# The compression's first layer as fp32 matmuls, two 64-column strips side by side, in a hybrid attention and MLP block

## The diff under test

The 16 pieces of the compression's first layer are no longer split. TensorE multiplies them as they landed, in fp32: a piece holds four 128 x 256 blocks, and each is one matmul with 64 columns of windows as the stationary operand, the blocks taking turns between the upper and the lower half of the columns, in which even and odd blocks are summed apart (they are added later by the `fold` product, as the halves were before). The windows stay whole in one buffer, without high and low parts; GpSimd builds one quarter of them instead of three, VectorE three. The splits of the first three pieces of the output projection are made at items 10, 12 and 14.

```diff
-UNIT_CMP = len(ORDER)
-UNIT_OUT = UNIT_CMP + 16
+UNIT_OUT = len(ORDER)
...
-SPLIT_AT = {UNIT_CMP + u + HL: item for item, units in UNITS_AT.items() for u in units}
+CMP_UNIT_AT = {u: item for item, units in UNITS_AT.items() for u in units}
+SPLITS_AT = {10: 0, 12: 1, 14: 2}
+SPLIT_AT = {UNIT_OUT + u: item for item, u in SPLITS_AT.items()}
...
-    wanted = [(SPLIT_AT.get(n, 0), 0, ("w", n)) for n in range(UNIT_CMP, UNIT_OUT + HL)]
+    wanted = [(CMP_UNIT_AT[u], 0, ("cmp", u)) for u in range(16)] + [(SPLIT_AT[n], 2, ("w", n)) for n in range(UNIT_OUT, UNIT_OUT + HL)]
...
+            if before == "cmp":
+                sp.wait_ge(s.cmp_used, y + 1)
+            elif before == "ada" and y >= PE_FIRST:
...
-        sp.dma_start(s.slots[SLOT[i]], A.weights[x] if kind == "w" else A.ada[x]).then_inc(s.landed[LANDED[i]], 16)
+        sp.dma_start(s.slots[SLOT[i]], {"w": A.weights, "ada": A.ada, "cmp": A.cmp}[kind][x]).then_inc(s.landed[LANDED[i]], 16)
...
-        xb = sb(chunk(5), "windows", [P, WCOLS // 2])
+        pcT = sb(chunk(5), "cmp_probsT", [64, NSA, P])
         fqT, nqT = sb(chunk(6), "fqT", [P, 8, P]), sb(chunk(7), "nqT", [P, 8, P])
-        xb_hi, xb_lo = sb(chunk(8), "windows_hi", [P, WCOLS], F32R), sb(chunk(10), "windows_lo", [P, WCOLS], F32R)
+        wins = sb(chunk(8), "windows", [P, 2, WCOLS])
...
-            xv = xb[:, :].rearrange("p (l g n) -> p l g n", g=NG, n=CW)
+            xv = wins[:, kv, a * WCOLS // 2:(a + 1) * WCOLS // 2].rearrange("p (l g n) -> p l g n", g=NG, n=CW)
...
-            pool.wait_ge(xl, 2)
-            windows(nc.gpsimd, 0, 1, xb_set)
+            windows(nc.gpsimd, 0, 1, keys_second)
             pool.wait_ge(tabs_in, 16)
             pool.wait_ge(turned, TASK["nq", 1] + 1)
             rope_queries(0)
-            pool.wait_ge(xl, 4)
-            windows(nc.gpsimd, 1, 0, xb_set)
             rope_queries(1)
             rope_keys(2, 0)
-            pool.wait_ge(xl, 6)
-            windows(nc.gpsimd, 1, 1, xb_set)
             rope_keys(4, 1)
...
             def hidden_unit(u):
                 kv, v = divmod(u, 8)
-                n = UNIT_CMP + u
-                pe.wait_ge(s.w_lo_ready, n + 1)
                 if u == 0:
                     await_task(pe, 3)
                 if u == 8:
-                    pe.wait_ge(h_kept, 2)
-                pe.wait_ge(xl, 4 * kv + v // 2 + 1)
-                wh, wl = halves(s, n)
-                for e in range(2):
-                    c = slice((2 * v + e) * P, (2 * v + e + 1) * P)
-                    mm = three_products(nc, s.mb[1][:, :], xb_hi[:, c], xb_lo[:, c], wh[:, e, :], wl[:, e, :],
-                                        (v, e) == (0, 0), (v, e) == (7, 1))
-                mm.then_inc(s.unit_used, 1)
+                    pe.wait_ge(h_kept, 1)
+                if v % 4 == 0:
+                    pe.wait_ge(*((values_set, 2 + v // 2) if kv else (keys_second, 2) if v else (keys_first, 2)))
+                i = PLACE["cmp", u]
+                landed(pe, s, i)
+                for e in range(4):
+                    j, c = 64 * (e % 2), (4 * v + e) * 64
+                    mm = nc.tensor.matmul(s.mb[1][j:j + 64, 0:CMP_HID], wins[:, kv, c:c + 64],
+                                          s.slots[SLOT[i]][:, e * CMP_HID:(e + 1) * CMP_HID], start=v == 0 and e < 2, stop=v == 7 and e >= 2)
+                mm.then_inc(s.cmp_used, 1)
...
-            def windows_hi(kv, i):
-
-                if kv == 0 and i < 2:
-                    act.wait_ge(xb_first, 2)
-                else:
-                    act.wait_ge(xb_set, 2 * (2 * kv + i // 2))
-                if kv:
-                    act.wait_ge(s.unit_used, UNIT_CMP + 2 * i + 2)
-                c = slice(i * QUARTER, (i + 1) * QUARTER)
-                nc.scalar.activation(xb_hi[:, c], xb[:, (i % 2) * QUARTER:(i % 2 + 1) * QUARTER], ACT.Copy).then_inc(xh, 1)
-
             def hidden(kv):
-                act.wait_ge(s.unit_used, UNIT_CMP + 8 * kv + 8)
+                act.wait_ge(s.cmp_used, 8 * kv + 8)
                 if kv:
                     act.wait_ge(turned, TASK["hidden", 0] + 1)
-                for half in range(2):
-                    rows = slice(half * 64, (half + 1) * 64)
-                    nc.scalar.activation(both[rows, :], s.mb[1][rows, half * CMP_HID:(half + 1) * CMP_HID], ACT.Copy).then_inc(h_kept, 1)
+                nc.scalar.activation(both[:, :], s.mb[1][:, 0:CMP_HID], ACT.Copy).then_inc(h_kept, 1)
...
-                if i == 0:
-                    windows_hi(0, 2)
-                    windows_hi(0, 3)
-                if i in (3, 4):
-                    windows_hi(1, 2 * (i - 3))
-                    windows_hi(1, 2 * (i - 3) + 1)
...
-                for u in splits_at(i):
-                    split_hi(nc, act, s, UNIT_CMP + u)
+                if i in SPLITS_AT:
+                    split_hi(nc, act, s, UNIT_OUT + SPLITS_AT[i])
                 if i in KEPT_AT:
+                    act.wait_ge(keys_second, 2)
+                    act.wait_ge(values_set, 4)
...
-            def windows_lo(kv, i):
-                dve.wait_ge(xh, 4 * kv + i + 1)
-                c = slice(i * QUARTER, (i + 1) * QUARTER)
-                nc.vector.tensor_tensor(xb_lo[:, c], xb[:, (i % 2) * QUARTER:(i % 2 + 1) * QUARTER], xb_hi[:, c].bitcast(F32),
-                                        ALU.subtract).then_inc(xl, 1)
...
-            windows(nc.vector, 0, 0, xb_first)
-            windows_lo(0, 0)
-            windows_lo(0, 1)
+            windows(nc.vector, 0, 0, keys_first)
...
-                if i == 0:
-                    windows_lo(0, 2)
-                    windows_lo(0, 3)
-                if i in (3, 4):
-                    windows_lo(1, 2 * (i - 3))
-                    windows_lo(1, 2 * (i - 3) + 1)
+                if i in (1, 2):
+                    windows(nc.vector, 1, i - 1, values_set)
...
-                for u in splits_at(i):
-                    split_lo(nc, dve, s, UNIT_CMP + u)
+                if i in SPLITS_AT:
+                    split_lo(nc, dve, s, UNIT_OUT + SPLITS_AT[i])
```

More of the change, by code:

```diff
@@ L135, in weight_stream @@
     given = 0
-    for n in range(LATE_FROM, UNIT_CMP):
+    for n in range(LATE_FROM, UNIT_OUT):
         due = min(max(pieces * cost[n - LATE_FROM] // cost[-1] - (n - LATE_FROM + 1), given), len(left))
@@ L180 @@
 START_END = PLACE["w", UNIT_Z - 2] + 1
-GROW = PLACE["w", UNIT_CMP]
+GROW = PLACE["w", UNIT_OUT - 1] + 1
 LAST_IN = {LATE[c]: UNIT_UP + 8 * (c + 1) for c in LATE_CHUNKS}
@@ L191, in spent_at @@
         return GROUP_AT[(x - PE_FIRST) // 2] if x >= PE_FIRST else i / len(STREAM) - 1
-    if x < UNIT_CMP + AHEAD:
+    if kind == "cmp":
+        return CMP_UNIT_AT[x]
+    if x < UNIT_OUT:
         return i / len(STREAM) - 1
     if x < UNIT_OUT + HL:
-        return SPLIT_AT.get(x, 0)
+        return SPLIT_AT[x]
     return ITEMS + 4 + x - UNIT_OUT - HL
@@ L239, in behind, with front_behind @@
     return PLACE["w", n] + 1
+def front_behind(n):
+    return behind(n) if n < UNIT_OUT else GROW
 def load_limit(consumed):
@@ L317, in lay_out @@
         first = np.stack([narrow if unit == Z else blocks[unit[0]][unit[1]] for unit in ORDER], 0)
-        weights = np.concatenate([first] + cmp_units + [out, up, down], 0)
+        weights = np.concatenate([first, out, up, down], 0)
         late = own_first(ada[:, :, 2:6], e, 3).reshape(KT, P, 8, HALF)[:, :, 0:7].transpose(2, 0, 1, 3).reshape(7 * KT, P, PIECE)
@@ L328, in lay_out @@
                                     w["cmp_pe_v"][0], forget], 0), P - KT - 6 - 2 * CMP_LEN - 1)
-        per_half.append({"weights": weights, "ada": np.concatenate([ada1, late], 0),
+        per_half.append({"weights": weights, "cmp": np.concatenate(cmp_units, 0), "ada": np.concatenate([ada1, late], 0),
                          "rows": np.stack([rows1, rows2], 1)})
@@ L355, in load_pieces @@
             before, y = STREAM[BEFORE[i]]
-            if before == "ada" and y >= PE_FIRST:
+            if before == "cmp":
+                sp.wait_ge(s.cmp_used, y + 1)
+            elif before == "ada" and y >= PE_FIRST:
                 sp.wait_ge(s.columns_used, (y - PE_FIRST) // 2 + 1)
@@ L423, in vector_stream @@
             split_lo(nc, dve, s, x)
-        elif x < PE_FIRST:
+        elif kind == "ada" and x < PE_FIRST:
             accumulate(nc, dve, s, x)
@@ L709, in _ @@
             split_hi(nc, act, s, 1)
-            for n in range(UNIT_CMP):
+            for n in range(UNIT_OUT):
                 b, u = ORDER[n]
@@ L721, in _ @@
                     high(q)
-                split_hi(nc, act, s, n + AHEAD)
+                if n + AHEAD < UNIT_OUT:
+                    split_hi(nc, act, s, n + AHEAD)
                 if early and not whole:
@@ L938, in _ @@
             stream(3, behind(AHEAD - 1))
-            for n in range(UNIT_CMP):
+            for n in range(UNIT_OUT):
                 b, u = ORDER[n]
-                first, last = behind(n - 1 + AHEAD), behind(n + AHEAD)
```

(28 more changed lines are left out.)

## What the kernel has to compute

```python
def _compress(x, pe, w1, w2):                 # x: (1, 512, 2 groups, 128)
    n_cmp = (T - CMP_LEN) // CMP_STRIDE + 1   # 31 windows of 32 tokens, stride 16
    idx = np.arange(n_cmp)[:, None] * CMP_STRIDE + np.arange(CMP_LEN)[None, :]
    xb = x[:, idx] + pe[None, None, :, None, :]
    xb = xb.transpose(0, 1, 3, 2, 4).reshape(B, n_cmp, G, CMP_LEN * D)
    return jax.nn.silu(xb @ w1) @ w2          # w1: (32 * 128, 256), w2: (256, 128)
...
proj = h @ w_in                               # queries, keys, values, gates
o_fox = _fox_attention(fq, fk, fv, log_f)     # 8 heads
k_cmp, v_cmp = _rms_norm(_compress(kc, ...)), _compress(vc, ...)
o_nsa = _nsa_attention(nq, k_cmp, v_cmp, ksl, vsl, kw, vw, gates)   # 8 heads, 3 branches
x = x + gate1 * (concat(o_fox, o_nsa) @ w_out)
x = x + gate2 * (square(relu(h2 @ w_up)) @ w_down)
```

## Where the time went without the edit

| | us |
|---|---|
| median of 3 runs | 954.29 |
| lowest, highest | 942.78, 956.12 |
| the profiled execution | 948.96 |
| its span (core 7, the slowest) | 947.2 |
| spans of the other cores | 925.0 to 944.2 |

### Its profile

How to read it: one execution, slowest core, us unless ns; L and a number is a source line. 1 busy time by engine, 2 the same in 40 slices (tenths; PEclk the granted TensorE clock), 3 DMA queues, 4 the chain that set the end, 5 groups by cost and what they waited for, 6 DMA issues and landing times. The chain is left out here.

```text
span 947.2 us, 10984 instructions; the slowest of 8 cores (925.0 to 947.2 us)
## 1 busy us (share of the span) xinstructions
PE 872.1 (92%) x3930; PEld 676.2 (71%) x3930; DVE 766.5 (81%) x1051; ACT 498.0 (53%) x741; POOL 82.8 (9%) x63
## 2 busy tenths in 40 slices
PE   5877999799999999999788899998999999999997
PEld 4665777588888888787555567766677777777775
DVE  6878988888677777889688564788888888888887
ACT  5244232142524233443545545767777777777774
POOL 0000000000000000000297000010111111110000
PEclk9899999888888889999999999999999999999999
DMA  9999999999598999999643999897899899899991
GB/s 274 341 268 327 311 311 323 292 338 313 175 296 279 311 305 314 328 320 317 212 155 134 299 339 318 246 316 230 285 335 328 294 323 313 283 330 327 336 333 52
DMA packets 75319, 272.98 MB, mean 288 GB/s; under 512 B 8406, under 2 KB 9177, under 8 KB 74752
## 3 DMA queue, kind: packets, MB, share of 16 engines
q1 hardware_dynamic: 75168, 272.15, 88.4%
q0 software_dynamic: 96, 0.12, 0.0%
HBM read 271.59 MB, written 0.52 MB: 287 GB/s over the span
## 5 line engine op out<-in xcount | busy, mean ns | idle before, releaser
L376 ACT ACTIVATE w_hi<-w_raw 128x1024 fp32r<-128x1024 f32 x160 | 168.5, 1060 | 212.7 <-DMA w_raw<-in_weights 129.2
L382 DVE TENSOR_TENSOR w_lo<-w_raw,w_hi 128x1024 fp32r<-128x1024 f32 x160 | 207.8, 1307 | 75.9 <-ACT w_hi L376 74.0
L469 PE MATMUL product_bank<-w_hi,act_hi 128*128 128x512 f32 x384 | 159.7, 416 | 18.9 <-DVE w_lo L382 10.7
L392 DVE CUSTOM_DVE_ANT_0 w_raw<-w_raw,c_spread 128x1024 f32<-128x1024 f32 x145 | 172.8, 1219 | 4.4 <-DMA w_raw<-in_ada 4.2
L382 DVE TENSOR_TENSOR w_lo<-keys_values,w_hi 128x1024 fp32r<-128x1024 f32 x120 | 153.4, 1286 | 23.7 <-ACT w_hi L376 20.1
L470 PE MATMUL product_bank<-w_lo,act_hi 128*128 128x512 f32 x384 | 158.1, 412 | 0.0
L471 PE MATMUL product_bank<-w_hi,act_lo 128*128 128x512 f32 x384 | 157.9, 411 | 0.0
L376 ACT ACTIVATE w_hi<-keys_values 128x1024 fp32r<-128x1024 f32 x120 | 127.2, 1061 | 40.7 <-PE product_bank L471 40.6
L469 PE MATMUL product_bank<-w_hi,o_hi 128*128 128x512 f32 x320 | 134.4, 420 | 7.6 <-DVE w_lo L382 2.4
L471 PE MATMUL product_bank<-w_hi,o_lo 128*128 128x512 f32 x320 | 125.7, 393 | 0.0
L470 PE MATMUL product_bank<-w_lo,o_hi 128*128 128x512 f32 x320 | 125.1, 391 | 0.0
(11 more groups left out here) (257 smaller groups left out, 1141.2 us busy)
## 6 DMA issues: line engine op xcount, KB each, us to landing
w_raw<-in_weights SPq DMA_DIRECT2D x160, 512.0 KB, 6.8
w_raw<-in_ada SPq DMA_DIRECT2D x154, 512.0 KB, 6.9
keys_values<-in_weights SPq DMA_DIRECT2D x120, 512.0 KB, 7.2
late_place<-in_weights SPq DMA_DIRECT2D x45, 512.0 KB, 7.0
front_work<-in_ada SPq DMA_DIRECT2D x9, 512.0 KB, 8.9
keys_values<-in_ada SPq DMA_DIRECT2D x7, 512.0 KB, 8.9
keys_values<-in_x SPq DMA_DIRECT2D x3, 1024.0 KB, 10.5
act_slots<-in_ada SPq DMA_DIRECT2D x6, 512.0 KB, 19.9
```

Source lines behind the costliest of these rows:

```text
L376: nc.scalar.activation(s.w_hi[:, n % HL], s.slots[SLOT[i]], ACT.Copy).then_inc(s.w_hi_ready, 1)
L382: nc.vector.tensor_tensor(s.w_lo[:, n % HL], s.slots[SLOT[i]], s.w_hi[:, n % HL].bitcast(F32), ALU.subtract).then_inc(s.w_lo_ready, 1)
L392: nc.vector.tensor_tensor_reduce(s.slots[SLOT[i]], s.slots[SLOT[i]], s.c_bc[:, (a % 2) * PIECE:(a % 2 + 1) * PIECE], 1.0, 0.0, ALU.mult, A ...
L469: nc.tensor.matmul(out, a_hi, b_hi, start=start, stop=False)
```

## Measured

The kernel now needs 2.7% less time.

| | before | after |
|---|---|---|
| median | 952.73 us (4 runs) | 936.48 us (4 runs) |
| lowest, highest | 942.78, 956.12 | 921.86, 959.77 |
| ratio, with its 95% interval | | 0.9727 [0.9656, 0.9797] |
| mean of the eight spans in the profiled execution | 934.2 us | 912.7 us |
| median span of cores 0 to 3, of cores 4 to 7 | 929.7, 938.5 | 911.2, 914.7 |

The kernel is faster by 2.7%. Two of the four runs after had one half of the chip at a lower clock and took 951.0 and 959.8 us; the ratio leaves such runs out, the median does not, so that the medians differ by 16 us and the ratio stands for about 26.

A forecast was written before the change was run, and what follows sets the result against it. Up to item 7 of attention neither TensorE nor DMA alone was taken to bound the kernel; GpSimd set a floor. Savings of about 6, 10 and perhaps 3 us were summed as 18, 954 to 936 us, 8 in 10 between 921 and 947.

The forecast's parts named there:

- the phases behind: Behind the attention stretch up to item 7: they should keep their length, since pieces still needed fit in idle DMA time.
- TensorE saves about 6 us: Compression's first layer in the attention phase: 96 fp32r matmuls, 21 to some 25 us, become 16 units of 17 us.
- the waits 10 us: TensorE up to item 7: waits of 6.6 us for low parts and 3.7 us for a ScalarE copy go.
- 3 us for VectorE's queue: VectorE's queue behind items 6 to 8 of the attention phase: perhaps 3 us more saved.
- The new unit: Eight records of fp32 matmuls on TensorE, strips side by side: 1.0 to 1.2 us each, 17 us for 16.
- GpSimd as a floor: GpSimd's last rotary step before item 7: chain ends 12 to 16 us earlier, so item 7 gains up to about 20 us.
- The way to the other side: Ring holds unsplit pieces, later pieces come late; with strips not overlapping, 1.7 us a unit, phase gives all back: 957 us.

## Review

### Why the kernel became faster, and where the prediction was right and wrong

The main cause: the 16 weight pieces of the compression's first layer no longer pass through VectorE and ScalarE. Before, VectorE's queue held back the first eight items of the attention phase: in the 61.1 us from their first scores to those of item 8 it was busy 49.0 us, 29.4 of them for 17 low parts, and waited 10.3 us for high parts from ScalarE. After the change this stretch is 40.1 us long. In the changed kernel with only the splits of those 16 pieces put back, their low parts all in this stretch, it was 58.5 us, and the whole kernel was at 0.998 [0.994, 1.002] of the time before. It was 58.4 us even where the splits were made and TensorE did not wait for them. So it is the place of the splits in the queues, ahead of each item's maximum and normalisation, that cost the time. Three of the 17 low parts belonged to the output projection; the change moves these behind the stretch, into items 10 to 14, and items 8 to 23 did not get longer for it (58.1 us before, 57.0 after, on core 0).

- *The time.* 936 us was forecast, with 921 to 947; the median measured is 936.5 us. That the two agree is luck: the four runs took 921.9, 922.0, 951.0 and 959.8 us, and 936.5 is the middle between 922.0 and 951.0. By the ratio, 0.9727 [0.9656, 0.9797], the change is worth 26 us, with 19 to 33 in the interval, where 18 were forecast; the spans of the eight cores in the profiled executions shortened by 21.5 us on average. The forecast of 18 us was low (and its terms, 6, 10 and 3, add up to 19). More than 2% faster, which had a chance of 0.42 against 0.53 for less, is what came: the whole interval lies beyond that mark (0.9797 at the highest).
- *Where.* The prediction put the gain into the stretch up to item 7 and expected the phases behind to keep their length. That held in the main: on the mean of six cores 20.5 us came up to item 8, 1.7 in the rest of attention, 1.1 behind it and none ahead of it.
- *"TensorE saves about 6 us."* The prediction added TensorE's shorter products to its shorter waits. By that account the term was too small: in the stretch on core 0 TensorE was busy 50.7 us and idle 10.4 before, 37.7 and 2.4 after, so 13.0 us less busy and 8.0 us less idle. The records of the three products cover 26.9 us there before (counted once where they overlap), where 21 to 25 were put, and the new ones 15.1 us, not 17. As a cause it was wrong in kind, for TensorE's work was not on the path: the kernel before with only one of its three products, 64 matmuls fewer, ran at 1.0003 [0.9966, 1.0040] of its time. How long the new products are matters only because the bound has moved to TensorE.
- *"And the waits 10 us", and 3 us for VectorE's queue.* The 10 us were 6.6 for low parts and 3.7 for a ScalarE copy. The low parts' wait went; the copy's is still 3.7 us on the slowest core after the change, with no window parts ahead of it any more. And VectorE's delay was priced too low. Waits that the profile puts at TensorE (8.2 us for low parts on core 0) count only the time in which TensorE had run dry, not the time for which its items came late. The size was to be had from VectorE's own row: about 59 of 61 us busy or waiting for ScalarE. With the splits put back alone the stretch was 18.4 us longer than in the changed kernel, and TensorE's clock in it fell from 0.98 to 0.87, so that part of the delay showed as longer products and not as waits.
- *The new unit.* 1.0 to 1.2 us was forecast, 0.94 us measured, and the strips do run side by side: with all blocks in one strip the records took 28.9 us instead of 15.1 and the stretch 54.2 instead of 40.1. The Trainium skill, "TensorE: Matmul & The Clock Gate", in its part on packing small matmuls, has column tiles run at once, 2.38 times as fast for three tiles of 32 columns; the trace agrees in kind, with 1.9 times for two of 64.
- *GpSimd as a floor.* The prediction had GpSimd's rotary chain end 12 to 16 us earlier and limit the gain to about 20 us. It ended 18.5 us earlier on the slowest cores (51.4 and 32.9 us behind the first scores), and was no limit: with two more quarters of the windows built on GpSimd, four instructions, the stretch stayed at 40.1 us, and the chain still had 2.2 us to spare. What was left out is that the rotary steps themselves got shorter once VectorE had no low parts to make beside them: the four instructions of a step take 4.5 us on average (core 0), and took 5.8; with the splits put back they took 6.2 (core 3). In the other direction, with the rotary work gone from the kernel before, a low part took 1.37 us instead of 1.78, and the stretch 52.9 us instead of 61.1: VectorE was busy 38.7 us instead of 49.0, and the stretch followed it. The Trainium skill, "SBUF — State Buffer", under who interferes with whom, says that a VectorE instruction with two SBUF inputs contends with a GpSimd instruction that reads SBUF, and that the reduction does not; the trace agrees with both (the maximum took 0.68 us either way).
- *The way to the other side.* Slots held until TensorE is done were to make later pieces late, and with strips that don't overlap, at 1.7 us a unit, the phase was to give all back. The slots did no harm: DMA ran at 0.75 of its engines in the stretch (0.47 before), and none of TensorE's waits in it or behind it is for a landing. The strips overlap; and where they were kept from it a unit took 1.8 us and the stretch was still 6.9 us shorter than before, so not all would have been given back.

### What to carry to other kernels

Where waits are spread thinly over a stretch, look not only at how long an engine waits but at whom it waits for. Here busy time and idle time fill the stretch for TensorE (50.7 and 10.4 us of 61.1) as well as for VectorE (49.0 and 10.3 for high parts). But TensorE's longest waits name VectorE, none of VectorE's names TensorE but only ScalarE's copies, and ScalarE's own longest wait (23.7 us) names VectorE again: VectorE's queue is the bound, and work taken off TensorE (15 us of matmuls) is worth nothing. In an in-order queue a side job delays everything behind it, so a job whose result nobody waits for can cost as much as one that is waited for (58.4 and 58.5 us). When the bound moves, the new form's own speed begins to count: with its strips not side by side the kernel would have kept only 6.9 of these 21 us.

### What the runs showed of the hardware

- fp32 matmuls of 128 x 64 against 256 columns, two by two in the two halves of the array: four of them (eight records) 0.94 us; in one half 28.9 us of records for 16 such groups instead of 15.1.
- VectorE's fp32 subtraction of two SBUF operands of 128 x 1024: 1.78 us on average with GpSimd busy 45 of 61 us beside it, 1.37 us with GpSimd busy 11 of 53.
- GpSimd's rotary step of four fp32 instructions: 5.8 us with VectorE busy 49 of 61 us beside it, 4.5 us with VectorE busy 26 of 40.
- With two thirds of the first layer's matmuls gone and no time gained, the granted clock of the stretch fell from 0.94 to 0.79 of full speed (0.93 to 0.95 on six cores of the kernel before, 0.76 to 0.85 on six cores of this one): TensorE waited more between its products, and ran those that were left slower, at no cost, since it was not the bound.
